# Moving the four gate products of the delta branch out of the triangular solve into the stage that builds the attention's queries and keys

### What does this kernel compute?

```python
z = h @ w_in
cq, ckv, k_rope, c_gate, qkv, d_b, d_a, d_gate = _split(z, ODD_WIDTHS)
q = (rmsnorm(cq, q_a_norm) @ w_uq).reshape(B, T, H_C, DQK_C)
kv = (rmsnorm(ckv, kv_a_norm) @ w_ukv).reshape(B, T, H_C, D_NOPE + DV_C)
...
oc = causal_attention(q, k, v_c).reshape(B, T, W_C) * jax.nn.silu(c_gate)
...
od = gated_delta_rule(dq, dk, dv, g, beta).astype(h.dtype)
od = rmsnorm(od, o_norm).reshape(B, T, W_D) * jax.nn.silu(d_gate)
return jnp.concatenate([oc, od], axis=-1) @ w_out
```

### Which lines change?

The product of d_gate (`chunks[5]`) is computed in `stage_mla_up` with that of c_gate: eight gate units instead of four, four pieces instead of two behind each of the 16 units, and the Silu of each on ScalarE there. `stage_delta` no longer has the pieces, nor the Silus or the waits for them. Since nothing reads the layer's input from `hT` after `stage_mla_up`, the attention writes its transposed rows straight into `hT[:, 0:4]`; before they went to a free part of the weight ring (`m_out`) and GpSimd copied them to `hT` in the delta stage. The ring is filled two chunks further in the first two stages.

```diff
@@ -1038,11 +1038,10 @@
     g.o_cgate = g.take(4, 512)
     g.o_low = g.take(4, 448)
     stage_odd_in(g, chunks, up[0] + 2)
-    stage_mla_up(g, up, chunks[4:5], out[0] + 1)
-    g.m_out = g.ring[:, g.slots[up[0]], 0:2048].rearrange("p (c n) -> p c n", c=4)
-    stage_mla_attention(g, out[0] + 1)
+    stage_mla_up(g, up, chunks[4:6], out[0] + 3)
+    stage_mla_attention(g, out[0] + 3)
     g.top = keep
-    stage_delta(g, chunks[5], up[0], out[0] + 4)
+    stage_delta(g, out[0] + 4)
     stage_out(g, XT, out, out[1] + 4)
     g.top = 0
 
@@ -1275,7 +1274,7 @@
     gain = [g.small[:, 320:512], g.take(DQK)]
     b = spare[0][:, 2560:2560 + 8 * DQK].rearrange("p (a h d) -> p a h d", a=4, h=2)
     gate_ready, gate_out = g.sig("gate_product_ready", "bank_read_by_scalar")
-    gate_units = [(0, t) for t in XT]
+    gate_units = [(c, t) for c in range(2) for t in XT]
     gate_bank = lambda d: g.psum[:, (2, 3, 6, 7)[d % 4], :]
     sq = g.take(2, 2, DQK)
     ss = g.take(4, 2)
@@ -1299,6 +1298,8 @@
                 if ks[0] == 0:
                     if t == 1:
                         g.weights_wait(pe, gates[c])
+                    if d >= 4:
+                        pe.wait_ge(*gate_out.at(d - 3))
                 w = g.weights(gates[c])
                 at, n = TILES[t]
                 for k in ks:
@@ -1323,7 +1324,7 @@
                     products(nc, g.psum[:, i % 2, :], [g.m_low[:, 2, t * P:(t + 1) * P]], [w[:, 0, 512 * half:512 * half + 512]]).then_inc(*ready.up())
                 if i in (7, 15):
                     g.chunk_used(up[i // 8], ready)
-                gate_piece(i // 4, range(2 * (i % 4), 2 * (i % 4) + 2))
+                gate_piece(i // 2, range(4 * (i % 2), 4 * (i % 2) + 4))
                 if i >= 3:
                     turn(i - 3)
             for i in range(len(units) - 3, len(units)):
@@ -1348,18 +1349,18 @@
             def take_gate(d):
                 c, t = gate_units[d]
                 act.wait_ge(*gate_ready.at(d + 1))
-                nc.scalar.activation(g.o_cgate[:, t - 1, :], gate_bank(d), ACT.Silu).then_inc(*gate_out.up())
+                nc.scalar.activation((g.o_cgate, g.o_dgate)[c][:, t - 1, :], gate_bank(d), ACT.Silu).then_inc(*gate_out.up())
 
             for i, (kind, t, half) in enumerate(units):
-                if i >= 4 and i % 4 == 0:
-                    take_gate(i // 4 - 1)
+                if i >= 2 and i % 2 == 0:
+                    take_gate(i // 2 - 1)
                 act.wait_ge(*copied.at(i + 1))
                 if i - 1 > 0:
                     act.wait_ge(*summed.at(i - 1))
                 nc.scalar.activation(sq[:, i % 2, :, :], b[:, i % 4, :, :], ACT.Square).then_inc(*squared.up())
                 if i >= 4:
                     place(i - 4)
-            take_gate(3)
+            take_gate(7)
             for i in range(len(units) - 4, len(units)):
                 place(i)
 
@@ -1524,7 +1525,7 @@
 
             def place_rows(t):
                 dve.wait_ge(*rows_turned.at(t + 1))
-                v.tensor_copy(g.m_out[:, :, t * P:(t + 1) * P], g.psum[:, 6 + t % 2, :].rearrange("p (c n) -> p c n", c=4)).then_inc(*rows_placed.up())
+                v.tensor_copy(g.hT[:, 0:4, META + t * P:META + (t + 1) * P], g.psum[:, 6 + t % 2, :].rearrange("p (c n) -> p c n", c=4)).then_inc(*rows_placed.up())
 
 
             for j in range(N + 2):
@@ -1538,7 +1539,7 @@
     g.top = mark
 
 
-def stage_delta(g, gate_chunk, low_chunk, ring_upto):
+def stage_delta(g, ring_upto):
 
     nc = g.nc
     NCH = 4
@@ -1553,8 +1554,6 @@
         "gains_loaded", "gate_applied", "scores_ready", "product_ready", "scan_step", "mixed_ready", "mixed_taken", "updates_ready", "state_ready")
     mixed, started, outs, squared, rooted, normed, rows_turned, rows_placed = g.sig(
         "outputs_ready", "outputs_placed", "output_rows_ready", "heads_squared", "norm_ready", "heads_normed", "rows_transposed", "rows_placed")
-    gate_ready, gate_out, latent_moved = g.sig("gate_product_ready", "bank_read_by_scalar", "transposed_moved")
-    g.used[low_chunk] = (latent_moved.sem, latent_moved.base + 4)
     vb, kd = g.take(4, HD, P), g.take(4, HD, P)
     LT, qkg, U = g.take(16, P), g.take(16, P), g.take(16, P)
     Uc, Tc = g.take(16, 32), g.take(16, 32)
@@ -1690,8 +1689,6 @@
                 last.then_inc(*solved.up())
 
             def update(n, x):
-                if n == 0:
-                    pe.wait_ge(*gate_out.at(3 + x))
                 pe.wait_ge(*news.at(half(n, x)))
                 for h in (2 * x, 2 * x + 1):
                     last = mm(H4(g.psum[:, 4 + x, :])[:, h % 2, :], kd[:, n, h, :], vn[:, h, :], start=True, stop=True)
@@ -1714,23 +1711,6 @@
                 for h in range(HD):
                     last = tr(pq(2)[:, h, :], o[n % 2][:, h, :], g.c("identity"))
                 last.then_inc(*rows_turned.up())
-
-            gate_pieces = iter([(t, k) for t in XT for k in range(KD)])
-
-            def gate_piece():
-
-                t, k = next(gate_pieces)
-                a, n = TILES[t]
-                if k == 0:
-                    if t == 1:
-                        g.weights_wait(pe, gate_chunk)
-                    if t < 3:
-                        pe.wait_ge(*scaled.at(t))
-                    else:
-                        pe.wait_ge(*gate_out.at(t - 2))
-                last = mm(g.psum[:, 4 + (t - 1) % 2, :], g.hT[:, k, a:a + n], g.weights(gate_chunk)[:, k, :], start=k == 0, stop=k == KD - 1)
-                if k == KD - 1:
-                    last.then_inc(*gate_ready.up())
 
             for h in range(HD):
                 turn(h, 8 + h)
@@ -1743,24 +1723,17 @@
             for n in range(1, 7):
                 lower(0, n)
                 if n > 1:
-                    gate_piece()
                     right(1, n - 1)
-                    gate_piece()
                 else:
                     turn_keys(2)
                 if n < 6:
                     left(0, n)
-                    gate_piece()
                 lower(1, n)
-                gate_piece()
                 right(0, n)
-                gate_piece()
                 if n == 1:
                     turn_keys(3)
                 if n < 6:
                     left(1, n)
-                    gate_piece()
-            g.chunk_used(gate_chunk, gate_ready)
             solve(0, 0)
             solve(0, 1)
             right(1, 6)
@@ -1829,25 +1802,17 @@
             diagonals(0)
             gammas(3)
             diagonals(1)
-            def take_gate(t):
-                act.wait_ge(*gate_ready.at(t))
-                nc.scalar.activation(g.o_dgate[:, t - 1, :], g.psum[:, 4 + (t - 1) % 2, :], ACT.Silu).then_inc(*gate_out.up())
-
             for n in range(1, 5):
                 level(0, n)
                 level(1, n)
-                if n in (2, 3):
-                    take_gate(n - 1)
             level(0, 5)
             place(0)
             level(1, 5)
-            take_gate(3)
             place_pairs(0)
             place(1)
             level(0, 6)
             place_pairs(1)
             level(1, 6)
-            take_gate(4)
             for n in range(NCH):
                 for x in range(2):
                     act.wait_ge(*solved.at(half(n, x)))
@@ -1909,10 +1874,8 @@
             pool.wait_ge(*gains_in.at(16))
             for n in range(NCH):
                 gate = H4(g.o_dgate[:, n, :])
-                pool.wait_ge(*gate_out.at(n + 1))
                 op(gate, gate, onorm.unsqueeze(1).to_broadcast([P, HD, P]), ALU.mult).then_inc(*gated.up())
             for n in range(NCH):
-                nc.gpsimd.tensor_copy(g.hT[:, n, META:META + SEQ], g.m_out[:, n, :]).then_inc(*latent_moved.up())
                 pool.wait_ge(*squared.at(HD * (n + 1)))
                 inverse_root(g, pool, so[:, n % 2, :], so[:, n % 2, :], 1.0 / P, gchain, rooted)
```

### Where does the old version spend its time?

The page is one execution under the profiler, slowest core; times in us unless marked ns, Lnnn a source line. Parts: engine busy times, 40 slices in busy tenths (PEclk is TensorE's granted clock), DMA queues, the critical chain, the costliest instruction groups (busy, mean ns, idle before and its releaser), DMA issues. The chain is left out here.

```text
span 2876.7 us, 37517 instructions
## 1 busy us (share of the span) xinstructions
PE 2604.3 (91%) x15322; PEld 1374.0 (48%) x15322; DVE 784.4 (27%) x1745; ACT 557.0 (19%) x1311; POOL 457.4 (16%) x682
## 2 busy tenths in 40 slices
PE   7997899988989999889999999849999899989994
PEld 4654444444554444455555555424455455444441
DVE  2305211353221221443212111120456241111112
ACT  2105112223221211541000010021345111000000
POOL 2616111061210121220000000020345000000001
PEclk9997999997999999999999999969999899999997
DMA  5211003100021321024999999851001079999996
GB/s 178 83 59 45 30 34 117 41 10 30 4 74 38 125 75 60 30 82 149 363 410 411 411 411 411 351 181 59 31 31 60 1 300 411 411 411 410 411 411 242
DMA packets 180272, 532.32 MB, mean 185 GB/s; under 512 B 21360, under 2 KB 31472, under 8 KB 180144
## 3 DMA queue, kind: packets, MB, share of 16 engines
q1 hardware_dynamic: 167536, 505.22, 45.3%
q10 hardware_dynamic: 10240, 16.79, 1.6%
q0 software_dynamic: 2368, 8.52, 0.9%
HBM read 507.26 MB, written 23.10 MB: 184 GB/s over the span
## 5 line engine op out<-in xcount | busy, mean ns | idle before, releaser
L344 PE MATMUL psum<-weight_ring,hidden_T 128*128 128x512 f32 (+2 forms) x1600 | 645.9, 562 | 4.5 <-PEq L459 1.6
L344 PEld LDWEIGHTS psum<-weight_ring,hidden_T 128*128 128x128 f32 x1600 | 303.0, 192 | 318.5 <-issue 253.7
L2850 PE MATMUL psum<-arena,hidden_T 128*64 128x512 f32 x1344 | 295.7, 592 | 0.0
L2839 PEld LDWEIGHTS psum<-hidden_T,arena 128*128 128x128 f32 x2304 | 266.8, 192 | 49.6 <-issue 49.6
L2839 PE MATMUL psum<-hidden_T,arena 128*128 128x128 f32 x2304 | 283.3, 278 | 0.0
L2862 PE MATMUL psum<-weight_ring,hidden_T 128*64 128x512 f32 x1024 | 238.0, 607 | 39.1 <-DMA weight_ring<-in_moe_w_down 38.2
L3087 POOL DMA_INDIRECT arena<-expert_rows_out,arena x18 | 22.0, 1222 | 1081.5 <-issue 546.1
L2850 PEld LDWEIGHTS psum<-arena,hidden_T 128*64 128x64 f32 x1344 | 100.1, 137 | 188.3 <-issue 188.3
L2850 PE MATMUL psum<-weight_ring,hidden_T 128*64 128x512 f32 x704 | 155.0, 592 | 0.0
L2862 PEld LDWEIGHTS psum<-weight_ring,hidden_T 128*64 128x64 f32 x1024 | 71.5, 139 | 159.0 <-issue 137.6
L344 PE MATMUL psum<-weight_ring,arena 128*128 128x512 f32 (+2 forms) x320 | 122.7, 524 | 11.8 <-PEq L1089 10.8
(11 more groups left out here) (525 smaller groups left out, 2823.7 us busy)
## 6 DMA issues: line engine op xcount, KB each, us to landing
arena<-in_moe_w_up SPq DMA_DIRECT2D x84, 2048.0 KB, 24.1
weight_ring<-in_moe_w_down SPq DMA_DIRECT2D x64, 2048.0 KB, 24.0
weight_ring<-in_moe_w_up SPq DMA_DIRECT2D x44, 2048.0 KB, 23.3
weight_ring<-in_hg_w_in SPq DMA_DIRECT2D x8, 2048.0 KB, 10.7
weight_ring<-in_ev_w_in SPq DMA_DIRECT2D x8, 1536.0 KB, 6.9
weight_ring<-in_fox_w_in SPq DMA_DIRECT2D x6, 2048.0 KB, 8.6
weight_ring<-in_od_w_in SPq DMA_DIRECT2D x5, 2048.0 KB, 7.8
weight_ring<-in_ple_w_gate SPq DMA_DIRECT2D x4, 2048.0 KB, 9.1
```

What stands on the lines that cost most here:

```text
L344: last = nc.tensor.matmul(out, l, r, start=i == 0, stop=i == len(left) - 1)
L2839: last = nc.tensor.matmul(g.psum[:, c // 4, (c % 4) * P:(c % 4 + 1) * P], keep[:, i, c * P:(c + 1) * P], row[:, i, :], start=i == 0, stop= ...
L2850: last = nc.tensor.matmul(g.psum[64 * q:64 * q + 64, 2 + n, :].rearrange("p (s c) -> p s c", s=2), xT[:, k // 4, k % 4, ROWS * n:ROWS * n ...
```

### How fast was the old version?

| | |
|---|---|
| median of three runs | 2878.53 us (2876.36 to 2880.3) |
| the profiled execution | 2878.53 us, span 2876.7 us |
| instructions | 37517 |
| PE (TensorE) busy | 2604.3 us, 91% |
| PEld (weight loads) busy | 1374.0 us, 48% |
| DVE (VectorE) busy | 784.4 us, 27% |
| ACT (ScalarE) busy | 557.0 us, 19% |
| POOL (GpSimd) busy | 457.4 us, 16% |
| mean granted clock of TensorE | 0.953 |

### What was expected?

Where the change acts, TensorE or short chains waiting on it were taken to bound the kernel. Queries and keys +20, solve -28, attention -2 gave about -10 us: 2868 us, from 2858 to 2878.

### Did it help?

Slower: a run takes 0.74% more time than it did.

The changed kernel takes 2899.07 us (2895.6 to 2902.78) against 2877.45 us before (2875.28 to 2880.3), four executions of each, a ratio of 1.0074 with a 95% interval of 1.006 to 1.0087. It is slower by about 22 us where 10 us less were forecast.

A forecast was written before the change was run, and what follows sets the result against it.

The forecast's parts named there:

- The cost in the stage of queries and keys: Stage of queries and keys: the four moved delta gate units lengthen it by about 20 us.
- its two terms: Queries and keys: 16 units at 1.72 us more each add 27.5 us; the tail behind the last gate product shrinks some 7 us.
- the return in the solve: Solve: 32 pieces at 1.06 us give back 34 us, less 6 us of new stalls; gain 28 us.
- new stalls: Solve: copies of ScalarE and VectorE between groups, which the pieces also covered, were taken to cost 6 us.
- the price: Solve: each piece costs 1.06 us from start to start, so 32 pieces give back 34 us.
- The way named for the other side: Solve: clock falls to half without dense products, groups and longer scan products cost 14 us more, 2885 us; slower 0.08.
- The attention was to have less of the half clock: Start of the attention: a shorter wait at the earlier stage's end may shorten the half-clock stretch, 2 us.
- the copies of GpSimd and the table load of ScalarE: The GpSimd copies and ScalarE table load that go lie beside the chain; no term in the sum.

### Why was the prediction wrong?

The change moved a product of 32 pieces, 64 dense matmul records, out of the solve, where most of them filled time in which TensorE would otherwise wait for its own instructions, into a stage where TensorE was nearly full. It costs 21.7 us in the stage of queries and keys and gives back 8.5 us in the solve; with longer half-clock stretches in the scan (+5.3 us) and the attention (+3.3 us) the kernel is 22 us slower (2899.07 against 2877.45 us).

- The cost in the stage of queries and keys was right in size: 20 us forecast, 21.7 measured. That is partly luck: its two terms were off and nearly cancelled. The stretch up to the last gate product grew by 23.6 us, not 27.5, and the tail shrank by 1.9 us (12.1 to 10.3), not 7: after the last product the squares, the root and the rotation on GpSimd still have to run, one unit after another.
- The step that failed is the return in the solve. 34 us were taken off at 1.06 us for each of 32 pieces, the distance from a piece's start to the next group's, with 6 us back for new stalls. Measured were 8.5 us. With the product taken out of the kernel altogether the solve gave 8.7 us and the kernel 6 us, so the price was wrong, whatever the new place costs.
- The main cause is the pace at which TensorE's instructions arrive. The first four of the solve's six levels are 1470 small records and as many weight loads, 11.5 blocks of 256 instructions, and a block comes every 3.3 to 3.9 us; at 3.6 us that is 41 us, against 39.1 us measured without the pieces and 43.2 us with 22 of them. With 512 more records and their loads, four blocks, the solve took 14.1 us longer. With 16 dense products put into it in place of the pieces, some 17 us of TensorE at the old price, it took 2.1 us longer. Before, the pieces kept TensorE busy while the next block came: PE's 59.8 us of 61.3 looked full, and most of the pieces filled time that is idle without them.
- The loop can be followed in the trace. A 16 KB packet of instructions begins 1.0 to 1.5 us after TensorE has started on a block, takes 0.9 to 1.2 us, and TensorE starts on the next 1.2 to 1.6 us after the packet's end. This holds at each of the 11 halts of the changed kernel. The DMA engines are 2% busy meanwhile, and about 2.6 us of a period of 3.6 us lie before and behind the packet.
- The last two levels are another matter. They gave back 4.4 us for 10 pieces, and one of the 11 halts lies there. Their granted clock fell from 1.00 to 0.50. With 5 dense products at full clock they took 14.2 us, with 10 they took 18.2 us, 0.79 us for each; by that price they would take 10.3 us with none at full clock, against 13.7 us measured at half. As an estimate the half clock costs at most 3.4 us there; less if the first five products filled idle time too.
- The page before didn't show this, but the timeline did. These rows of the kernel before stand in the solve; the program text has no wait at these points, and the idle time ends with "issue", 3.8 to 3.9 us apart:

```profile
757.49 1.13 PE L1731 MATMUL psum<-weight_ring,hidden_T 128*128 128x512 f32 x2 [0.54 <-issue]
...
761.41 0.25 PE L1629 MATMUL psum<-arena 32*32 32x32 f32 x5 [0.42 <-issue]
...
765.23 0.28 PE L1645 MATMUL psum<-arena 32*32 32x32 f32 x10 [0.17 <-issue]
```

- The way named for the other side, that the clock falls to half in the solve, came true as an event (mean 0.56 in the solve, 0.99 before) and its time, 2885 us, was still too low. As the reason for the long levels 1 to 4 it fell: with 16 dense products in the solve the clock there was 0.97 and TensorE halted as before. It does explain the scan, 37.8 us at a mean clock of 0.77 against 32.5 us at 0.89: over the six kernels measured the scan takes about 0.5 us more for each us at half clock, and the 7.9 us at half clock that the solve leaves behind are by this, as an estimate, 4 us of its 5.3. The rest is 9.5 us of later half-clock stretches instead of 7.2, whose cause is open. With 32 dense products in the solve the scan takes 30.9 us.
- The attention was to have less of the half clock, by 2 us. It has more, and takes 3.3 us longer: it starts at half clock and leaves it after about 27 us instead of 22, in each run with eight gate units ahead of it (57.9 to 58.0 us), and as before with four (54.7 us). Why is open.
- That the copies of GpSimd and the table load of ScalarE lie beside the chain agrees with the kernel without any product of d_gate, which lacks them too: its solve gave 8.7 us and its scan took 1.6 back, about 7 us, against about 6 us for the kernel.

### What carries over to other kernels?

Before dense work is taken out of a stretch of many small matmuls, count its instructions (a float32 product here is two matmul records and two loads), divide by 256 and multiply by the period at which TensorE starts again there. The stretch doesn't shrink below about that time, and dense products up to it are nearly free: 11 of them in levels 1 to 4 made these 1.6 us longer. Do this for each part of the stretch, because the last two levels here, with fewer instructions for their time, were held by it at one point only. A TensorE that is 98% busy says nothing of what a part of its work is worth; short idle times with no releaser, evenly spaced and inside a group, are the sign. And a product moved to another stage is paid there nearly in full if TensorE is nearly full there: 23.6 us of 27.5 here.

### What did the runs show of the hardware that was not expected?

While it was starved, TensorE got some 256 instructions (about 128 records of 32x32 products with their loads) for every 3.3 to 3.9 us, one 16 KB packet for each period, at half and at full clock alike, with the DMA engines 2% busy. The packet was not under way ahead of time: it began about 1.1 us after TensorE had started on the block before. TensorE is busy with such a block for 1.34 us at a clock of 0.97 and for 1.93 us at 0.50.
